# A hybrid trunk layer on one core: attention weights turned ahead of a projection, expert sums begun from ALPHA times h2, layer norms finished on VectorE

## The chip, the core and the metric

The kernel runs on one core of a Trainium2 chip. The metric is the time of one execution in microseconds (us), taken on the device. TensorE (PE in the profile) does the matrix products and transposes and writes PSUM; ScalarE (ACT), VectorE (DVE) and GpSimd (POOL) do the rest; SyncE (SP) issues nearly all DMAs. The engines are ordered by semaphores alone, and each runs its own list in order.

## What is computed

One layer for 1024 prompt rows and 8 sequences of 16 sample rows (1152 rows of width 1024, nine tiles of 128), all in float32:

```python
p = x @ w_in                                     # RWKV part and attention part
o_a, rwkv_state, shift = rwkv_branch(p_a, ...)
q, k, v = split_diff(p_b)                        # 4 heads, two 64-wide halves each
attn = softmax(half 0) - lam * softmax(half 1)   # scores with a distance bias, chunk-causal
o_b = diff_output(attn @ v)                      # RMS norm over 128, times subln * (1 - lam_init)
mix = concat([o_a, o_b]) @ w_out
h1 = layer_norm(ALPHA * x + mix)
h2 = layer_norm(ALPHA * h1 + mem_attend(h1, mk, mv, wq, wo))   # 256 memory rows, 4 heads
y = layer_norm(ALPHA * h2 + hier_moe(h2))        # 32 experts in 4 groups, top 2 of a group
```

layer_norm is (x - mean) / sqrt(var + 1e-5) * g + b. The prompt attends to the products of mem_prompt with mem_wk and mem_wv (outputs too), each sample sequence to its own cache.

## The kernel before

The program is a row of blocks; at the end of a block all engines meet, so a block ends with its last engine or the last DMA that SP waits for.

**attention_heads** (0 to 638 us). A loop over the four heads. TensorE makes queries and keys (six jobs of 1152 columns' thirds), values and turned keys, which leave through the two banks of `psT`; every use of a bank is a "job", counted by `pj_full` (filled by TensorE) and `pj_evac` (copied by ScalarE), and job j waits until job j-2 was copied. Then come ten units u (eight prompt blocks of growing width, two of samples). For each, VectorE adds the bias and takes the maximum (L319), ScalarE exponentiates (L414), VectorE combines both halves into `at` (L336, semaphore `at_ready`), TensorE turns it (L524), ScalarE copies it to `aT` (L421), and TensorE multiplies it with the values (L531, L538). In unit u TensorE runs scores(u+1) (L505), one third of a projection of an RWKV input block (L452), then the transposes and the product of u. Behind unit 9 come a root over all units, the scaling of `osb` (L355), its transposes (L555) and the copies into rows 4 + h of `mixT` (L434, L438); then the next head begins.

**rwkv** (638 to 1325 us) isn't touched.

**mix_norm_and_prompt_memory** (1333 to 1543 us). Nine tiles of mix product (L1437), the memory keys after the sixth, the memory values at the end (L1447), with `mem_wk` in the buffer `wq` and `mem_wv` in `wo`. LN1: VectorE sums, takes statistics and normalises; GpSimd multiplies by g and adds b (L1423, L1425). SP also clears y_rows, nine tiles, from a zeroed tile (L1396), and at the end loads `mem_wo` and stores `out_mem_v`, for which it waits.

**memory_and_router** (1543 to 1986 us). Per tile t: query product two tiles ahead (L1702), scores, softmax, values, one sample sequence beside it, output product (L1733), residual (L1951) and LN2, again with g and b on GpSimd (L1671, L1673), store of h2, and a tile later its transposes (L1709), router logits (L1715), the choice of experts on VectorE (choose) and ranks (L1726). One tile `r` holds h2. Tile 8 (samples) comes behind the loop.

**route** and **experts** (1986 to 2741 us). Tables, then 16 passes of two expert blocks: gathered h2 rows, products with w1 and w3 (L2271), sigmoid, product with w2 (L2281), times the gate, added into y_rows by an indirect DMA with accumulation. SP loads the weights and, in nine of the passes, a tile of h2 into `kept`.

**combine** (2741 to 2800 us). Loads y_rows, then per tile: ALPHA * h2 + y on VectorE (L2399), statistics (L2402), normalising on ScalarE (L2384), times g on GpSimd (L2373), plus b on GpSimd for even tiles (L2376) and on VectorE for odd ones (L2419), store.

Of the kernel before, what the change touches and what calls it, by code (L numbers as in the profile page):

```python
# [5 lines left out]
F32 = mybir.dt.float32  # L6
I32 = mybir.dt.int32
ALU = mybir.AluOpType
# [4 lines left out]
P = 128  # L13
# [86 lines left out]
def attention_heads(nc, xT, mixT, ident, fixed, pa_d, io):  # L100

    c = ExitStack()
    with c:
# [57 lines left out]
        NPROJ = 12  # L161
        JOBS = NPROJ + sum(groups) + 3
# [95 lines left out]
        def _(dve):  # L258
# [8 lines left out]
            dve.nop().then_inc(s_biased, 1)  # L267

# [92 lines left out]
        def _(act):  # L361
# [16 lines left out]

            act.nop().then_inc(pj_evac, 1)
# [7 lines left out]
            with act.Fori(0, HEADS) as h:  # L387
# [45 lines left out]
                for n in range(2):  # L433
                    nc.scalar.activation(mixT[:, ds(4 + h, 1), HALF * n:HALF * n + HALF].rearrange("p o t -> p (o t)"),  # L434
                                         bank(), ACT.Copy, scale=sub[:, 0:1]).then_inc(pj_evac, 1)
                src = bank()[:, 0:2 * P].rearrange("p (b i) -> p b i", i=32)[:, :, 0:DS]
                dst = mixT[:, ds(4 + h, 1), SEQ:T].rearrange("p o (b i) -> p (o b) i", i=DS)
                nc.scalar.activation(dst, src, ACT.Copy, scale=sub[:, 0:1]).then_inc(pj_evac, 1)  # L438
                assert job[0] == JOBS

        @block.tensor
        def _(pe):
            pe.nop().then_inc(proj_done, 1)
            pe.nop().then_inc(pv_done, 1)

# [15 lines left out]
            with pe.Fori(0, HEADS) as h:  # L461
# [10 lines left out]
                for n in range(2):  # L472
                    for q in range(3):
# [13 lines left out]
                pe.wait_ge(pj_evac, 1 + JOBS * h + 6)  # L487
# [30 lines left out]
                def weighted_values(u):  # L518
# [8 lines left out]

                    pe.wait_ge(pj_evac, 1 + JOBS * h + first_job[u] + groups[u])
# [16 lines left out]
                for u in range(10):  # L545
                    if u < 9:
                        scores(u + 1)
                        n = FIRST_BLOCKS + u // 3
                        project(HEAD_BLOCKS * h + n, u % 3, n % HEAD_BLOCKS, h + n // HEAD_BLOCKS)
                    weighted_values(u)  # L550
                pe.wait_ge(o_scaled, h + 1)
                for q in range(3):
                    o = bank()
                    for u in range(4 * q, min(4 * q + 4, 10)):
                        mm = nc.tensor.transpose(o[:, (u % 4) * P:(u % 4) * P + P], osb[:, u, :], ident[:])  # L555
                    mm.then_inc(pj_full, 1)
                assert job[0] == JOBS

            pe.wait_ge(pj_evac, 1 + JOBS * HEADS)
# [2039 lines left out]
```

## Time and profile before

| | us |
|---|---|
| median of 3 runs (2802.8 to 2809.38) | 2805.17 |
| the profiled run | 2801.4 |
| its span, first to last instruction | 2799.6 |
| TensorE busy in the span | 2286.9 (82%) |
| VectorE busy | 877.6 (31%) |
| ScalarE busy | 542.2 (19%) |
| GpSimd busy | 364.4 (13%) |

The page gives a busy time for each engine over the whole span. The stages have different limits, so a stage must be read by itself: by windows of the span (busy time and TensorE's granted clock, 1.00 is 2.4 GHz and 0.50 is 1.2 GHz), by the waits (who waited for whom), and by the timeline (each instruction or group with start, length, and in brackets the idle time before it with what ended it). Matrix products are listed with modelled ends that overlap the next start. PEld is the weight load, which runs beside PE.

### The profile page before, as it was taken

To read this page: it belongs to the slowest core of one execution; us is meant where nothing else is said; L and a number is where in the kernel's file an instruction comes from. 1 tells how busy PE (TensorE), PEld (TensorE's weight loads), DVE (VectorE), ACT (ScalarE), POOL (GpSimd) and SP (SyncE) were. 2 spreads that over 40 slices of the span, in tenths; PEclk is the share of its full clock that TensorE was granted. 3 is DMA by queue.
4 is the path that set the end of the run, shared out by engine and by line. 5 is a ranking of instruction groups with operands and counts; after the bars stand their busy time and mean duration, and the time that the engine had idled before them with its cause. 6 is when DMAs were issued, how large, how long until landed. Compare 5 with 4: busy or idle time off the path is not lost. (4 is left out here: it accounts for less than half of the span.)

```text
span 2799.6 us, 45366 instructions
## 1 busy us (share of the span) xinstructions
PE 2286.9 (82%) x18816; PEld 1708.1 (61%) x18816; DVE 877.6 (31%) x1874; ACT 542.2 (19%) x1253; POOL 364.4 (13%) x479
## 2 busy tenths in 40 slices
PE   7989898991766666676898899998499999999990
PEld 4656565651666556553343767674388787878870
DVE  1121313034676767764211022323311111111115
ACT  1232313132232323320000112121001101011112
POOL 4000000000211111100221001101301111111115
PEclk9999999995787888997999899999599999999995
DMA  5222212101000001000814322210599999999963
GB/s 177 58 61 55 62 45 62 30 24 57 15 15 16 15 16 29 2 4 16 335 59 155 129 68 69 68 53 23 208 316 346 351 339 348 344 340 326 328 209 142
DMA packets 201937, 372.02 MB, mean 133 GB/s; under 512 B 10833, under 2 KB 92881, under 8 KB 201554
## 3 DMA queue, kind: packets, MB, share of 16 engines
q1 hardware_dynamic: 192306, 335.53, 34.0%
q0 software_dynamic: 9504, 34.61, 4.7%
q8 instruction: 102, 1.67, 0.3%
q14 instruction: 25, 0.20, 0.0%
HBM read 318.07 MB, written 52.04 MB: 132 GB/s over the span
## 5 line engine op out<-in xcount | busy, mean ns | idle before, releaser
L2271 PEld LDWEIGHTS pH<-gathered_T,moe_w 128*128 128x128 f32 x4096 | 461.0, 192 | 7.2 <-issue 7.2
L2271 PE MATMUL pH<-gathered_T,moe_w 128*128 128x128 f32 x4096 | 461.0, 275 | 0.0
L452 PE MATMUL ps_proj<-xT,w_block 128*128 128x384 f32 x672 | 234.4, 503 | 17.1 <-DMA xT<-in_xT_ 10.6
L2281 PE MATMUL pY<-moe_w,hidden_T 128*128 128x512 f32 x512 | 230.3, 592 | 0.0
L452 PEld LDWEIGHTS ps_proj<-xT,w_block 128*128 128x128 f32 x672 | 127.5, 195 | 117.4 <-issue 21.3
L1154 PE MATMUL ps_rwkv<-x_transposed,y_level 64*64 64x64 f32 x1376 | 76.7, 273 | 133.1 <-DVE y_level L873 133.0
L2327 DVE TENSOR_TENSOR sigmoid<-sigmoid,pH 128x512 f32<-128x512 f32 x32 | 22.0, 687 | 450.0 <-ACT sigmoid L2315 450.0
L744 POOL TENSOR_TENSOR level_n<-grams,level_masks 128x256 f32<-128x256 f32 x104 | 87.5, 862 | 500.1 <-DVE grams L881 412.7
L1154 PEld LDWEIGHTS ps_rwkv<-x_transposed,y_level 64*64 64x64 f32 x1376 | 67.9, 184 | 137.0 <-issue 98.8
L2281 PEld LDWEIGHTS pY<-moe_w,hidden_T 128*128 128x128 f32 x512 | 92.3, 190 | 91.8 <-issue 91.8
L1702 PE MATMUL pS<-h_T,mem_wq 128*128 128x128 f32 x1152 | 133.1, 278 | 10.6 <-ACT h_T L1826 10.6
L1437 PE MATMUL ps_mix<-w_out,mixT 128*128 128x512 f32 x288 | 128.5, 609 | 13.5 <-DMA w_out<-in_w_out 13.5
L1702 PEld LDWEIGHTS pS<-h_T,mem_wq 128*128 128x128 f32 x1152 | 131.4, 194 | 12.9 <-ACT h_T L1826 12.9
L476 PE MATMUL psT<-xT,w_head 128*128 128x384 f32 x384 | 132.9, 510 | 1.6 <-ACT mixT L438 1.6
L319 DVE CUSTOM_DVE_ANT_0 scores<-psS,bias_prompt 128x128 f32<-128x128 f32 (+7 forms) x64 | 45.9, 755 | 227.5 <-PE psS L505 217.1
L1733 PE MATMUL pS<-mem_wo,mem_oT 128*128 128x512 f32 x256 | 112.0, 595 | 2.4 <-DVE mem_oT L1989 2.4
L476 PEld LDWEIGHTS psT<-xT,w_head 128*128 128x128 f32 x384 | 76.6, 201 | 57.0 <-issue 7.4
L2241 POOL DMA_INDIRECT y_rows<-expert_out,slots_to_scatter x32 | 51.4, 1605 | 460.0 <-DVE expert_out L2337 322.0
L2315 ACT ACTIVATE sigmoid<-pH 128x512 f32<-128x512 f32 x32 | 19.1, 597 | 469.8 <-PE pH L2271 469.8
L1437 PEld LDWEIGHTS ps_mix<-w_out,mixT 128*128 128x128 f32 x288 | 56.1, 196 | 84.6 <-issue 69.7
L2337 DVE TENSOR_SCALAR expert_out<-pY,gates 128x512 f32<-128x512 f32 x64 | 48.0, 751 | 179.2 <-PE pY L2281 179.2
L1733 PEld LDWEIGHTS pS<-mem_wo,mem_oT 128*128 128x128 f32 x256 | 48.0, 190 | 63.6 <-issue 57.4
(430 smaller groups left out, 3345.6 us busy)
## 6 DMA issues: line engine op xcount, KB each, us to landing
moe_w<-in_moe_w SPq DMA_DIRECT2D x96, 2048.0 KB, 14.4
mixT<-in_cache_mem_kT SPq DMA_DIRECT2D x8, 1024.0 KB, 6.3
cache_mem_v<-in_cache_mem_v SPq DMA_DIRECT2D x8, 1024.0 KB, 5.0
pa_tile<-pa_rows SPq DMA_DIRECT2D x8, 903.0 KB, 6.7
w_block<-in_w_in SPq DMA_DIRECT2D x14, 512.0 KB, 4.2
w_head<-in_w_in SPq DMA_DIRECT2D x12, 512.0 KB, 6.6
h<-h_rows SPq DMA_DIRECT2D x10, 512.0 KB, 3.4
xT<-in_xT_ SPq DMA_DIRECT2D x3, 1536.0 KB, 11.4
```

What stands on the lines that cost most here:

```text
L319: ins = nc.vector.tensor_tensor_reduce(S[:, u % 2, k, 0:w], psS[:, k, 0:w], tab, 1.0, -3e38, ALU.add, ALU.max, st[:, k:k + 1])
L452: mm = nc.tensor.matmul(psP[:, 0:CH], w[:, b, k, :], xT[:, k, CH * q:CH * q + CH], start=k == 0, stop=k == KT - 1)
L476: mm = nc.tensor.matmul(o[:, 0:CH], wh[:, k, n, :], xT[:, k, CH * q:CH * q + CH], start=k == 0, stop=k == KT - 1)
L744: nc.gpsimd.tensor_tensor(N[:, g, l % 2, :, :], G[:, g, :, 0, :], lmask[:, l:l + 1, :].broadcast_to([P, 4, CHUNK]), ALU.mult).then_inc(lev ...
L1154: mm = nc.tensor.matmul(ps[rows, 4 * g + 1, 64 * j:64 * j + 64], Y[rows, g, j, :], XT[rows, g, j, :], start=True, stop=True)
L1437: mm = nc.tensor.matmul(ps[:, j % 3, HALF * n:HALF * n + HALF], mixT[:, k, P * t:P * t + P], w[:, k, HALF * n:HALF * n + HALF], start=k == ...
L1702: mm = nc.tensor.matmul(pS[:, D + P * cb:D + P * cb + P], wq[:, k, P * cb:P * cb + P], hT[:, k, :], start=k == 0, stop=k == KT - 1)
L1733: mm = nc.tensor.matmul(pS[:, HALF * n:HALF * n + HALF], src[:, k, :], wo[:, k, HALF * n:HALF * n + HALF], start=k == 0, stop=k == KT - 1)
L2241: nc.gpsimd.indirect_dma_start(out=y_d, out_offset=bass.IndirectOffsetOnAxis(ap=gt[:, u:u + 1], axis=0), in_=y[:, u, :], in_offset=None, c ...
L2271: mm = nc.tensor.matmul(pH[:, u, z, P * n:P * n + P], w[:, u, k, P * n:P * n + P], xT[:, u, k, :], start=k == 0, stop=k == KT - 1)
L2281: mm = nc.tensor.matmul(pY[:, z, :], hT[:, u, k, :], w2[:, u, k, HALF * z:HALF * z + HALF], start=k == 0, stop=k == 3)
L2337: nc.vector.tensor_scalar(y[:, u, HALF * z:HALF * z + HALF], pY[:, z, :], gate[:, u:u + 1], None, ALU.mult).then_inc(y_c, 1)
```

## The change

- **Heads.** In unit u the transposes (`turn_weights`) stand ahead of the projection and the product behind it. The turning of a head's outputs moves from the head's end into the next head, between its queries and its keys: three more jobs there, three fewer at the end. Head 0 turns `osb`, which VectorE cleared; the last head's outputs are turned behind the loop. The result goes to row 3 + h of `mixT`.
- **LN1, LN2.** VectorE does the affine: (x - mean) * g while ScalarE takes the root, then times 1/root plus b. GpSimd has no part in it.
- **Expert sums.** y_rows isn't cleared in the mix stage. In the memory stage ScalarE makes ALPHA * h2 in two halves and SP stores them to y_rows; the experts add to that. `r` has two tiles, `kept` no h2, and combine takes no h2.
- **Loads.** `mem_wo` and `out_mem_v` are issued in the memory stage, ahead of ln2_g. VectorE normalises the last tile of h2 before it routes tile 7.
- **LN3.** VectorE does the affine as above; for tiles 2, 4, 6, 8 ScalarE makes the sum and the sum of squares, for the others VectorE takes bn_stats.

```diff
@@ attention_heads, ScalarE
+            def outputs(to, bank):
+                for n in range(2):
+                    nc.scalar.activation(to[:, HALF * n:HALF * n + HALF], bank(), ACT.Copy,
+                                         scale=sub[:, 0:1]).then_inc(pj_evac, 1)
...
                 for n in range(3):
                     nc.scalar.copy(qT[:, CH * n:CH * n + CH], bank()[:, 0:CH]).then_inc(pj_evac, 1)
+                outputs(mixT[:, ds(3 + h, 1), :].rearrange("p o t -> p (o t)"), bank)
@@ attention_heads, TensorE
                 for n in range(2):
+                    if n:
+                        pe.wait_ge(o_scaled, h + 1)
+                        turn_outputs(bank)
                     for q in range(3):
                         o = bank()
...
                     if u < 9:
                         scores(u + 1)
+                    turn_weights(u)
+                    if u < 9:
                         n = FIRST_BLOCKS + u // 3
                         project(HEAD_BLOCKS * h + n, u % 3, n % HEAD_BLOCKS, h + n // HEAD_BLOCKS)
                     weighted_values(u)
-                pe.wait_ge(o_scaled, h + 1)
-                for q in range(3):
...
+            pe.wait_ge(o_scaled, 1 + HEADS)
+            turn_outputs(last_bank)
@@ mix stage, SP and VectorE
-            sp.wait_ge(kv_mm, 8)
-            sp.dma_start(wo[:], io["mem_wo"]).then_inc(wo_in, 16)
-            sp.wait_ge(kv_c, 8)
-            sp.dma_start(io["out_mem_v"], mv[:]).then_inc(kv_out, 16)
...
+                link(nc.vector.scalar_tensor_tensor(r[:, u, :], r[:, u, :], st[:, u, 0:1], g[:], ALU.subtract,
+                                                    ALU.mult))
                 dve.wait_ge(root, j + 1)
                 link(nc.vector.reciprocal(st[:, u, 4:5], st[:, u, 3:4]))
+                nc.vector.scalar_tensor_tensor(r[:, u, :], r[:, u, :], st[:, u, 4:5], b[:], ALU.mult,
+                                               ALU.add).then_inc(h_ready, 1)
@@ memory stage, SP, ScalarE and VectorE
             load_keys(0)
             load_values(0)
+            sp.dma_start(wo[:], io["mem_wo"]).then_inc(wo_in, 16)
+            sp.dma_start(io["out_mem_v"], mv[:]).then_inc(mv_out, 16)
             sp.dma_start(g[:], io["ln2_g"].broadcast_to([P, D])).then_inc(w_in_, 16)
...
+            def sum_rows(t):
+                act.wait_ge(r_ready, t + 1)
+                if t >= 1:
+                    act.wait_ge(y0_out, 32 * t)
+                for n in range(2):
+                    ins = nc.scalar.activation(y0[n], r[:, t % 2, HALF * n:HALF * n + HALF], ACT.Copy, scale=ALPHA)
+                ins.then_inc(y0_made, 1)
...
+            residual(PT)
+            normalise(PT)
             take_logits(PT - 1)
             choose(PT - 1)
             take_ranks(PT - 1)
-            residual(PT)
-            normalise(PT)
@@ combine, ScalarE and VectorE
+            for t in range(NT):
+                if t % 2 == 0 and t // 2 < len(BY_ACT):
+                    row_sums(t // 2)
+                deviation(t)
+                if t % 2 == 0 and t // 2 < len(BY_ACT):
+                    row_squares(t // 2)
...
             for t in range(NT):
-                sums(t)
-                shift(t)
-                if t > 1 and t % 2 == 0:
-                    offset(t - 1)
+                spread(t)
+                if t % 2 == 0 and t // 2 < len(BY_ACT):
+                    mean(t // 2)
+                apply(t)
```

In combine, `row_sums(n)` and `row_squares(n)` are one pass of ScalarE each over tile BY_ACT[n] = 2, 4, 6, 8 (Copy and Square with accum_out), row_squares waits for `mean(n)` of VectorE, and mean(n) waits for row_sums(n). `deviation(t)` is the root, `spread(t)` the variance, and `apply(t)` the affine in two scalar_tensor_tensor around the reciprocal.

## Rows read from the trace of the kernel before

**Rows 1.** Windows: stretch and length, busy of PE, PEld, DVE, ACT, POOL, granted clock, DMA

```profile
341.00:344.00 3.00, 2.49 (x10) 1.69 (x10) 0.00 (x0) 1.73 (x3) 0.00 (x0) 0.50 1.10 322
...
2050.00:2730.00 680.00, 676.92 (x4611) 551.79 (x4610) 90.61 (x126) 73.46 (x110) 95.01 (x152) 1.00 0.94 325
...
640.00:1325.00 685.00, 431.31 (x8160) 369.00 (x8160) 449.10 (x778) 182.64 (x379) 87.54 (x104) 0.80 0.07 19
```

**Rows 2.** Waits in the heads: who waited for whom, us in total, times, longest

```profile
PE psO L531 <- ACT attn_T L421: 19.9, 32, 0.7
...
PE psT L524 <- DVEq L338: 3.7, 4, 0.9
```

**Rows 3.** Timeline (start, us, instruction) of TensorE in units 0 and 5 of head 1

```profile
251.84 0.70 PE L505 MATMUL psS<-kT,qT 64*128 64x256 f32 x4 [1.10 <-DVEq L323]
252.47 5.43 PE L452 MATMUL ps_proj<-xT,w_block 128*128 128x384 f32 x16
...
300.14 0.82 PE L524 MATMUL psT<-ident,attn 128*128 128x128 f32 x6
301.69 1.60 PE L531 MATMUL psO<-v_tok,attn_T 128*128 128x128 f32 x12 [0.73 <-ACT attn_T L421]
```

**Rows 4.** Timeline of VectorE in units 0 and 5 of head 1

```profile
253.15 0.35 DVE L336 SCALAR_TENSOR_TENSOR attn<-scores,softmax_stats 128x128 f32<-128x128 f32 x1
...
294.27 1.02 DVE L336 SCALAR_TENSOR_TENSOR attn<-scores,softmax_stats 128x768 f32<-128x768 f32 x1
...
295.65 1.09 DVE L319 CUSTOM_DVE_ANT_0 scores<-psS,bias_prompt 128x896 f32<-128x896 f32 x1 [0.37 <-DVE attn L336]
```

**Rows 5.** Timeline at the start of head 0 and between heads 1 and 2

```profile
53.22 31.12 PE L476 MATMUL psT<-xT,w_head 128*128 128x384 f32 x96
...
58.58 0.48 ACT L400 COPY qT<-psT 128x384 f32<-128x384 f32 x1 [2.99 <-PE psT L476]
...
335.73 0.38 PE L538 MATMUL psO<-v_tok,attn_T 128*32 128x128 f32 x2
...
344.07 34.24 PE L476 MATMUL psT<-xT,w_head 128*128 128x384 f32 x96 [0.55 <-ACT mixT L438]
...
352.55 0.48 ACT L400 COPY qT<-psT 128x384 f32<-128x384 f32 x1 [7.14 <-PE psT L476]
```

**Rows 6.** Timeline at the end of the mix stage, and one issue's time to landing

```profile
1526.48 0.59 ACT L1486 COPY mem_v<-ps_memory 128x512 f32<-128x512 f32 x1 [6.28 <-PE ps_memory L1447]
...
1543.60 0.81 SPq L1610 DMA_DIRECT2D h<-h_rows  x2
...
out_mem_v_rows<-mem_v SPq DMA_DIRECT2D x1, 1024.0 KB, 16.0
```

**Rows 7.** Timeline at the start of the memory stage

```profile
1550.64 16.67 PE L1702 MATMUL pS<-h_T,mem_wq 128*128 128x128 f32 x128 [1.16 <-ACT h_T L1826]
...
1560.44 0.18 DVE L1967 CAST numbers<-iota_int 128x36 f32<-128x36 int32 x1 [56.99 <-DMA router_bias<-in_b_expert]
...
1569.45 14.56 PE L1702 MATMUL pS<-h_T,mem_wq 128*128 128x128 f32 x128 [1.27 <-ACT h_T L1826]
...
1589.01 1.22 DVE L1971 TENSOR_REDUCE mem_stats<-pS 128x4 f32<-128x1024 f32 x1 [28.23 <-PE pS L1748]
```

**Rows 8.** Timeline at the end of the memory stage

```profile
1963.40 1.21 DVE L1951 SCALAR_TENSOR_TENSOR h<-h,pS 128x1024 f32<-128x1024 f32 x1
...
1972.65 1.97 PE L1709 MATMUL pM<-ident,h 128*128 128x128 f32 x8 [9.96 <-POOL h L1673]
```

**Rows 9.** Instructions on out_rows in the last stage: durations in ns (min/median/max), first and last start

```profile
L2402 DVE BATCH_NORM_STATS2 bn_stats<-out_rows x18: 675/685/695, 2746.1 to 2788.6; 128x6 f32<-128x512 f32 x18
L2399 DVE SCALAR_TENSOR_TENSOR out_rows<-h_kept,expert_sums x9: 1217/1226/3250, 2744.8 to 2784.9; 128x1024 f32<-128x1024 f32 x9
L2384 ACT ACTIVATE out_rows<-out_rows,ln_stats x9: 1240/1241/1242, 2748.6 to 2790.5; 128x1024 f32<-128x1024 f32 x9
...
L2376 POOL TENSOR_TENSOR out_rows<-out_rows,ln_b x5: 2337/2341/2346, 2752.4 to 2794.3; 128x1024 f32<-128x1024 f32 x5
```

More of the change, by code:

```diff
@@ L432, in _, with last_bank @@
                 nc.scalar.activation(rst[:, 1, :], rst[:, 0, :], ACT.Sqrt).then_inc(rms_sqrt, 1)
[L433 to L438, printed above, removed]
-                assert job[0] == JOBS
+                assert job[0] == JOBS
+            last_job = [0]
+            def last_bank():
+                j = last_job[0]
+                last_job[0] += 1
+                act.wait_ge(pj_full, JOBS * HEADS + j + 1)
+                return psT[:, j % 2, :]
+            outputs(mixT[:, 3 + HEADS, :], last_bank)
         @block.tensor
@@ L444, in _, with turn_outputs @@
             pe.nop().then_inc(pv_done, 1)
+            def turn_outputs(bank):
+                for q in range(3):
+                    o = bank()
+                    for u in range(4 * q, min(4 * q + 4, 10)):
+                        mm = nc.tensor.transpose(o[:, (u % 4) * P:(u % 4) * P + P], osb[:, u, :], ident[:])
+                    mm.then_inc(pj_full, 1)
             def project(n, q, b, turn):
@@ L1640, in _ @@
                     store(t - 1)
+                    store_sum_rows(t - 1)
                 if t + 2 < DB:
@@ L2394, in link @@
                 dve.wait_ge(ch, n[0])
-            def sums(t):
-                dve.wait_ge(y_in[t], 16)
-                link(nc.vector.scalar_tensor_tensor(r[:, t, :], h[:, t, :], ALPHA, ya[:, t, :], ALU.mult,
-                                                    ALU.add))
-                for k in range(2):
-                    ins = nc.vector.bn_stats(bn[:, t, k, :], r[:, t, HALF * k:HALF * k + HALF])
-                link(ins)
-                link(nc.vector.bn_aggr(st[:, t, 0:2], bn[:, t].rearrange("p n s -> p (n s)")))
-                link(nc.vector.tensor_scalar(st[:, t, 2:3], st[:, t, 1:2], LN_EPS, None, ALU.add))
-                dve.nop().then_inc(var, 1)
@@ L2422, in _, with spread @@
-            dve.wait_ge(h2_in, 16 * (NT + 2))
+            def spread(t):
+                if t in BY_ACT:
+                    dve.wait_ge(squares, BY_ACT.index(t) + 1)
+                    V.tensor_scalar(st[:, t, 0:1], st[:, t, 6:7], -1.0, None, ALU.mult)
+                    link(V.tensor_scalar(st[:, t, 2:3], st[:, t, 7:8], 1.0 / D, LN_EPS, ALU.mult, ALU.add))
+                else:
+                    dve.wait_ge(y_in[t], 16)
+                    for k in range(2):
+                        ins = V.bn_stats(bn[:, t, k, :], r[:, t, HALF * k:HALF * k + HALF])
+                    link(ins)
+                    link(V.bn_aggr(st[:, t, 0:2], bn[:, t].rearrange("p n s -> p (n s)")))
+                    link(V.tensor_scalar(st[:, t, 2:3], st[:, t, 1:2], LN_EPS, None, ALU.add))
+                dve.nop().then_inc(var, 1)
@@ new lines, in mean, with apply @@
+            def mean(n):
+                t = BY_ACT[n]
+                dve.wait_ge(total, n + 1)
+                V.tensor_scalar(st[:, t, 6:7], st[:, t, 5:6], -1.0 / D, None, ALU.mult).then_inc(mean_known, 1)
+            def apply(t):
+                link(V.scalar_tensor_tensor(r[:, t, :], r[:, t, :], st[:, t, 0:1], g[:], ALU.subtract, ALU.mult))
+                dve.wait_ge(root, t + 1)
+                link(V.reciprocal(st[:, t, 4:5], st[:, t, 3:4]))
+                V.scalar_tensor_tensor(r[:, t, :], r[:, t, :], st[:, t, 4:5], b[:], ALU.mult,
+                                       ALU.add).then_inc(ready, 1)
```

187 lines of the change are left out of this document (93 added, 94 removed).

## The prediction

> **What bounds the kernel now.** I read the views in this order. First the busy times by stretch, for where TensorE has gaps. In the expert stage it has none: 676.92 us busy of 680 at a granted clock of 1.00 [rows 1], though nine loads of h2 run in that stretch. Work taken out of that stage gives nothing. The RWKV stage (640 to 1325) isn't touched by the diff. So the gain has to come from the heads, from the seam between the two memory blocks, from the end of the memory stage and from the last stage. Second, for the heads, the waits: TensorE waits 32 times, 19.9 us in total, for the copy of the turned attention weights (L531 <- L421) and 3.7 us for the last unit's weights [rows 2]. Third the timeline, for the order in one unit [rows 3, 4], between two heads [rows 5], at the seam [rows 6, 7], at the end of the memory stage [rows 8], and the instructions of the last stage [rows 9].
>
> **Heads, part 1: turning ahead.** Before, TensorE runs scores(u+1), a projection of 5.3 us, the transposes of unit u, waits for ScalarE's copy, then multiplies. After, the transposes come ahead of the projection, which covers the copy. In the row of unit 5 six transposes start at 300.14 and the product at 301.69 [rows 3]: 1.55 us. Six transposes at their pitch of 0.11 need 0.66, so 0.89 is free time; the view calls 0.73 of it idle, 0.16 more per place. Nine of ten units in each of four heads have this: 36 x (19.9/32 + 0.16) = 28.2 us. The wait ahead of the last unit's transposes goes as well, since its exponentials no longer queue behind a late copy: 3.7 + 4 x 0.16 = 4.3 us. A new wait comes in unit 0: TensorE is through with scores(1) at 252.47, but the weights are combined only at 253.15 + 0.35 [rows 3, 4], about 253.6 with the semaphore; the projection used to hide that. 4 x 1.1 = 4.5 us. Behind this wait stand the projection and everything else of the head, so it counts in full. Net **28.0 us**.
>
> Does the chain through VectorE and ScalarE become late instead? From the transposes of unit u on: scores to VectorE 0.2, two biased maxima at 896 wide 2 x 1.1 + 0.4, two exponentials of about 1.0 + 0.2, combining 0.5 + 1.15 (next to 1.02 at 768 wide): some 6.8 us; at 1024 wide about 7.4 [rows 4]. TensorE needs 0.7 + 5.3 + 1.5 and the next scores of 0.9 to 1.9 [rows 3]: 8.4 to 9.4. At least 1 us is left, so I cost it at nothing.
>
> **Heads, part 2: outputs turned inside the next head.** Before, from the last product of a head (335.84, the second of the two from 335.73) to the next head's first projection (344.07) pass 8.2 us [rows 5]: square sums, a root, scaling, transposes, three evacuations. The clock meanwhile falls to 0.50 [rows 1], and the first projection job is copied 8.48 us after its start (344.07 to 352.55) where the first head's takes 5.36 (53.22 to 58.58) [rows 5]: 3.1 us more. After, TensorE goes on with three query jobs, some 15 us, under which root and scaling (5 us) disappear. Then come ten transposes in three jobs on two PSUM banks, each waiting for an evacuation: 0.43 of transposes, then ScalarE's 0.48 and twice 0.69 in turn before key job 0 finds its bank free; my walk gives 2.15 us. Bounds: 1.1 (the transposes alone) and 3.6 (nothing overlaps). Three seams: 3 x (8.2 + 3.1 - 2.15) = 27.5. Head 0 now turns a cleared buffer, 2.15 for nothing; the last head's tail stays as it was. Net **25.3 us**. The clearing of the buffer lies in VectorE's idle time ahead of the first products.
>
> **Mix stage.** The stage ends when ScalarE copied the last piece of mem_v at 1527.07; then out_mem_v is issued behind the 4 MB of mem_wo and lands 16.0 us later, and the next block starts at 1543.60 [rows 6]. Both DMAs move into the memory stage, so it starts at about 1527.6: **16.0 us**. The nine clears of y_rows and GpSimd's affine go; VectorE gets 2 x 1.22 for 0.81 per tile there, under 14 us of products: nothing. Moved past on SP: mem_wo and out_mem_v (5 MB) now stand ahead of ln2_g, ln2_b, both router biases, cache set 1 and h1 tile 2. The biases were in at 1560.44, 16.8 us into the block, and VectorE's first real work is at 1589.01, 45.4 us in [rows 7]. The same 5 MB took 16.0 us at the seam, so the biases come at 33, in time; tile 2 follows at about 36 and is wanted at 46. Cost nothing, bound 16. mem_wo itself is wanted 70 us in.
>
> The first query product ran 16.67 us where the second took 14.56 [rows 7], its clock lower after 21 us without work. After, the idle time is still about 5 us. Idle time of 4.7 us between heads already brought 0.50 [rows 1, 5], so I give it no gain; the bound is 2.1.
> The Trainium skill (TensorE: Matmul & The Clock Gate, Part 1: The HAM clock gate) says that the throttled state is the default and that activity releases it. By that rule too the first product starts slow and the sum keeps its 0 here; a chip that stayed at its upper level would add the 2.1.
>
> **Memory loop.** TensorE bounds it. VectorE's normalise grows by 1.6 us per tile (two scalar_tensor_tensor of 1.22 for one tensor_scalar of 0.81) and delays the next maxima, whose results have some 8 us to spare; GpSimd's two passes go. The new waits in residual() are on stores and transposes a whole tile old. ScalarE's two copies per tile (1.2 us) and the sum-row stores lie in its idle time; on SP they hold the next keys back by some 3 us of about 40. The last turn of the loop has no query product to hide under, so there 0.5 us is lost. **End of the stage:** before, TensorE idles 9.96 us until 1972.65 for residual, normalise and GpSimd's passes of tile 8, which VectorE begins at 1963.40, behind the routing of tile 7 [rows 8]. After, VectorE does tile 8 first. Its chain of 1.22 + 1.29 + 0.6 + 1.22 + 0.2 + 1.22 ends near 1960.5, so routing of tile 7 starts 2.6 us later, and the transposes of tile 8 follow it directly: 9.96 - 2.6 = 7.3. With the 0.5 lost above, which everything inherits, and the root's latency now covered (0.4): **7.3 us**.
>
> **Experts.** 0, as above. **Last stage.** Before, VectorE starts at 2744.8 and GpSimd ends at 2794.3 + 2.34 [rows 9]. After, five tiles cost 2 x 0.65 + 0.25 + 0.2 + 2 x 1.27 + 0.2 = 4.55, four tiles whose sums ScalarE makes 3.3; a scalar_tensor_tensor costs its median 1.22, not the 3.25 beside GpSimd. 5 x 4.55 + 4 x 3.3 = 36.0. ScalarE needs 2 x 1.45 + 0.4 per 7.9 us. New wait: in tile 0 the mean of tile 2 stands ahead of apply, and it waits for that tile's load (about 2747.5) and one pass of 1.24 + 0.2: 2.6 us late. 2744.8 + 36.0 + 2.6 = 2783.4 for 2796.6: **13.3 us** (bounds 10 and 16).
>
> **Sum.** 28.0 + 25.3 + 16.0 + 7.3 + 13.3 = 89.9 us. The profiled run took 2801.4 (span 2799.6), 3.8 below the median 2805.17 of runs from 2802.8 to 2809.38. So 2711.5 for its like, and **2715 us** as the median.
>
> **Rivals.** (a) The sum holds in all stages: 0.75; 2705 to 2727 by the bounds. (b) The weights arrive late after all, as the exponentials of unit u+1 lag: then the 28.0 of turning ahead goes, 2743; against it stands the slack of at least 1 us worked out above. 0.06. (c) The load queue decides at the start of the memory stage: if the biases or tile 2 come as late as 5 MB plus all the rest at half the rate seen, up to 16 us return, 2731. 0.07. (d) A piece does less than it says, the last stage first: if ScalarE's passes or the loads hold VectorE, 8 to 12 us return, 2725. 0.05. (e) **Slower:** denser work costs TensorE its clock in the heads. Granted 0.80 is seen in the RWKV stage [rows 1]; the heads hold some 540 us, and at 0.86 they lose 540/0.86 - 540 = 88 us, about the whole gain; at 0.80 they lose 135 and the kernel takes 2850. It decides from 0.86 down. Against it: 680 us of denser work at 1.00 [rows 1]. 0.03. (f) ScalarE reloads a table around each squaring in the last stage: root and square alternate there, and a load lasted 1.28 us at the top of that stage. Eight loads are 10.3 us; ScalarE then fills some 6 of 7.9 us, most of it hidden, so 1 to 4 us, at most 10: 2719. 0.04.
> The Trainium skill (ScalarE: Activation LUTs, Table sets: the hidden batching unit) says that functions are loaded by set and that a change of set costs a load, with copy among the cheap functions in every set. By that rule (f) hangs on whether root and square share one.
>
> **How the numbers follow.** Forecast 2715. The range 2703 to 2731 holds (a), (c), (d), (f) and leaves out (b), (e) and a little of (a) on either side, together under 0.2. A difference under 0.2% (5.6 us) couldn't be told from no change here. Only (e) ends above it: faster 0.96, same 0.01, slower 0.03.
>
> **What would show it.** L531's waits for L421 gone but for the last unit of each head, and a wait of about 1.1 us ahead of the first transposes; no idle of 4.7 us between heads, and query jobs all 5.2 us; the gap at the seam about 4 us until the first transposes; the routing block about 7 us nearer to the last query product; TensorE without gaps in the experts as before; the last stage about 42 us instead of 55. Wrong if a granted clock under 0.9 stands in the heads, or if a wait of TensorE for DMA shows in the first 50 us of the memory stage.

## The result, and the profile after

The changed kernel takes **2710.15 us** (median of runs from 2707.56 to 2715.72) where the kernel before takes 2803.99 (2801.5 to 2809.38) beside it: a ratio of **0.9666**, 95% interval 0.9643 to 0.9688. The forecast was 2715 with a range of 2703 to 2731. The profiled execution took 2712.4 us, its span is 2710.6 for 2799.6: 89.0 us less, where the sum said 89.9. That the two agree so well is partly luck, as the stages show.

Both kernels by stage, in busy times by stretch (stretch and length, busy of PE, PEld, DVE, ACT, POOL with their instructions, granted clock, DMA share, GB/s). Each stretch runs from the first DMA issue of a stage to that of the next: heads, RWKV, mix, memory, routing with experts, last stage. First the kernel before:

```profile
0.00:638.11 638.11, 563.53 (x2804) 367.47 (x2804) 131.63 (x401) 171.55 (x508) 33.76 (x125) 0.96 0.21 63
638.11:1333.21 695.10, 431.31 (x8160) 369.00 (x8160) 449.10 (x778) 182.96 (x379) 87.85 (x105) 0.80 0.07 19
1333.21:1543.60 210.39, 185.10 (x432) 82.18 (x432) 34.62 (x63) 8.54 (x21) 43.16 (x19) 0.94 0.49 187
1543.60:1986.21 442.61, 390.36 (x2504) 298.52 (x2504) 113.39 (x395) 85.52 (x207) 44.46 (x30) 0.95 0.19 64
1986.21:2741.45 755.24, 716.64 (x4916) 590.94 (x4916) 107.38 (x170) 79.30 (x119) 115.80 (x186) 0.97 0.93 320
2741.45:2799.60 58.15, 0.00 (x0) 0.00 (x0) 41.44 (x67) 14.28 (x19) 39.42 (x14) 0.50 0.40 162
```

The changed kernel:

```profile
0.00:590.01 590.01, 550.46 (x2814) 364.51 (x2814) 132.45 (x402) 182.22 (x511) 33.77 (x125) 0.97 0.23 68
590.01:1282.14 692.13, 440.47 (x8160) 377.23 (x8160) 449.05 (x778) 182.74 (x379) 85.88 (x105) 0.78 0.07 19
1282.14:1475.99 193.85, 184.87 (x432) 82.35 (x432) 49.60 (x72) 8.64 (x21) 0.00 (x0) 0.97 0.40 152
1475.99:1910.72 434.73, 390.62 (x2504) 298.90 (x2504) 121.61 (x404) 94.88 (x225) 2.08 (x12) 0.96 0.25 88
1910.72:2664.92 754.20, 716.49 (x4916) 590.81 (x4916) 107.38 (x170) 79.30 (x119) 115.78 (x186) 0.97 0.91 314
2664.92:2710.60 45.68, 0.00 (x0) 0.00 (x0) 33.23 (x59) 12.23 (x26) 0.00 (x0) 0.50 0.52 207
```

The differences are 48.1, 3.0, 16.5, 7.9, 1.0 and 12.5 us. Predicted were 53.3, 0, 16.0, 7.3, 0 and 13.3. The heads gave five less, and the RWKV stage, which the diff doesn't touch, gave three. GpSimd is gone from the mix and the last stage.

**Heads.** The waits of TensorE in the heads (who waited for whom, us, times, longest; the window ends at 580 us, short of the last head's end), to be held against [rows 2]:

```profile
PE psS L532 <- DVEq L324: 4.4, 4, 1.1
PE psT L551 <- DVEq L339: 3.9, 4, 1.1
...
PE psO L567 <- ACT attn_T L432: 2.1, 3, 0.7
```

The 32 waits for the turned weights of units 0 to 7 are gone, and so are unit 8's. Only the last unit still waits, 0.7 us in each head (L567). The predicted new wait is there (L551 for L339, up to 1.1). The timeline of TensorE in head 1 shows what the sum didn't have, in unit 0, and below it unit 5 [rows 3]:

```profile
237.36 0.49 PE L532 MATMUL psS<-kT,qT 64*128 64x128 f32 x4 [0.70 <-ACT k_tok L417]
238.97 0.70 PE L532 MATMUL psS<-kT,qT 64*128 64x256 f32 x4 [1.11 <-DVEq L324]
240.82 0.47 PE L551 MATMUL psT<-ident,attn 128*128 128x128 f32 x1 [1.15 <-DVEq L339]
241.08 8.32 PE L476 MATMUL ps_proj<-xT,w_block 128*128 128x384 f32 x16
249.24 0.38 PE L560 MATMUL psO<-v_tok,attn_T 128*128 128x128 f32 x2
...
281.85 0.87 PE L551 MATMUL psT<-ident,attn 128*128 128x128 f32 x6
282.56 5.33 PE L476 MATMUL ps_proj<-xT,w_block 128*128 128x384 f32 x16
287.72 1.50 PE L560 MATMUL psO<-v_tok,attn_T 128*128 128x128 f32 x12
```

The same sixteen records of a projection take 5.33 us in unit 5 and 8.32 behind the three short waits of unit 0. The granted clock of that stretch (columns as above) is 0.64, and 1.00 in the next unit; of its two levels, 1.2 and 2.4 GHz, the lower one holds for most of it:

```profile
241.10:249.20 8.10, 8.10 (x17) 4.47 (x17) 1.77 (x8) 1.36 (x5) 0.00 (x0) 0.64 0.88 231
250.70:256.00 5.30, 5.30 (x20) 3.18 (x19) 2.24 (x8) 1.68 (x5) 0.00 (x0) 1.00 0.10 37
```

Between two heads the idle time of [rows 5] is gone, the query jobs run at full clock, and the sequence that turns the outputs takes 203.39 - 201.13 = 2.26 us (predicted 2.15):

```profile
185.55 15.75 PE L503 MATMUL psT<-xT,w_head 128*128 128x384 f32 x48
201.13 1.93 PE L467 MATMUL psT<-ident,o_units 128*128 128x128 f32 x10
203.39 15.75 PE L503 MATMUL psT<-xT,w_head 128*128 128x384 f32 x48 [0.34 <-ACT mixT L383]
```

**Memory stage**, its start and its end [rows 7, 8]:

```profile
1479.89 1.94 PE L1719 MATMUL pT<-ident,h 128*128 128x128 f32 x8 [4.77 <-DMA h<-h_rows]
...
1482.99 15.97 PE L1736 MATMUL pS<-h_T,mem_wq 128*128 128x128 f32 x128 [1.16 <-ACT h_T L1860]
...
1506.48 0.18 DVE L2020 CAST numbers<-iota_int 128x36 f32<-128x36 int32 x1 [52.57 <-DMA router_bias<-in_b_expert]
...
1896.32 0.63 PE L1760 MATMUL pS<-hot_before,cols_of_sequence 128*128 128x32 f32 x2 [5.40 <-DVE both_hot L1972]
...
1897.19 1.95 PE L1743 MATMUL pM<-ident,h 128*128 128x128 f32 x8
```

TensorE now waits 4.77 us at the seam, for the load of the first tile of h1; the prediction had about 4. The biases are in 30.5 us into the stage (predicted 33), 14 us ahead of VectorE's first real work. The transposes of tile 8 follow the ranks of tile 7 without idle time.

**Last stage** [rows 9]. VectorE starts as far behind the first load as before (3.3 us), then stands still for ScalarE's first sum:

```profile
2669.81 0.15 DVE L2467 TENSOR_SCALAR ln_stats<-ln_stats 128x1 f32<-128x1 f32 x1
2672.47 1.06 ACT L2424 ACTIVATE row_scratch<-out_rows 128x1024 f32<-128x1024 f32 x1 [24.37 <-DMA out_rows<-y_rows]
...
2673.64 1.28 ACT L2436 ACT_TABLE_LOAD   x1
2673.65 0.15 DVE L2474 TENSOR_SCALAR ln_stats<-ln_stats 128x1 f32<-128x1 f32 x1 [3.69 <-ACT row_scratch L2424]
2673.72 1.28 DVE L2478 SCALAR_TENSOR_TENSOR out_rows<-out_rows,ln_stats,ln_g 128x1024 f32<-128x1024 f32 x1
```

### The profile page after: what moved, and what is told of

It reads as the page before. It is cut to its first block and busy times, and to the rows that moved or that the text cites. A ratio compares the mean times of both kernels' runs of the same rounds, so it can differ in the third digit from the quotient of the medians.

```text
span 2710.6 us, 45391 instructions
## 1 busy us (share of the span) xinstructions
PE 2282.9 (84%) x18826; PEld 1713.8 (63%) x18826; DVE 893.3 (33%) x1885; ACT 560.0 (21%) x1281; POOL 237.5 (9%) x428
## 5 line engine op out<-in xcount | busy, mean ns | idle before, releaser
L1736 PE MATMUL pS<-h_T,mem_wq 128*128 128x128 f32 x1152 | 132.4, 278 | 10.6 <-ACT h_T L1860 10.6
L1736 PEld LDWEIGHTS pS<-h_T,mem_wq 128*128 128x128 f32 x1152 | 130.7, 194 | 12.9 <-ACT h_T L1860 12.9
L503 PE MATMUL psT<-xT,w_head 128*128 128x384 f32 x384 | 125.9, 488 | 1.4 <-ACT mixT L383 1.4
```

The costliest lines, as they stand in the source:

```text
L503: mm = nc.tensor.matmul(o[:, 0:CH], wh[:, k, n, :], xT[:, k, CH * q:CH * q + CH], start=k == 0, stop=k == KT - 1)
L1736: mm = nc.tensor.matmul(pS[:, D + P * cb:D + P * cb + P], wq[:, k, P * cb:P * cb + P], hT[:, k, :], start=k == 0, stop=k == KT - 1)
```

## Experiments

The three sets of runs (1 to 4, 5 to 8, 9 to 12) ran on three chips, where the median of the kernel before was 2805.94, 2811.15 and 2808.49 us. So ratios are compared across sets, and the size of an effect is read from the stage it sits in, in one profiled execution per kernel. Even there something else moves: the first query job of head 0, ahead of which nothing was edited, starts anywhere from 51.6 to 54.8 us. All kernels but the eighth start from the changed kernel.

**1. Undo turning ahead.** In all units:

```diff
-                    turn_weights(u)
                     if u < 9:
                         n = FIRST_BLOCKS + u // 3
                         project(...)
+                    turn_weights(u)
```

> The transposes of the attention weights stand behind the projection again in all units; all else as in the changed kernel. Theory: in the changed kernel TensorE waits 1.15 us for the weights of unit 0, and the projection right behind it runs 7.95, 8.32, 6.79 and 7.73 us in the four heads where the kernel before has 6.77, 5.43, 6.45 and 5.43 (granted clock 0.64 to 0.69 in that stretch), 6.7 us in all that the prediction did not count. So turning ahead is worth 28.0 - 6.7 = 21.3 us: the heads get some 21 us longer, about 2731 us. Rival: turning ahead is worth its predicted 28.0 us and the 6.7 us belong to something else: 2738 us.

Measured: 2738.21 us, ratio 0.9752 (0.9729 to 0.9776); the heads are 26.1 us longer, 0.9 of it ahead of the first query job. That lies nearer to the rival's 28, but both had the parts wrong. I split a head at its third scores. From the first scores to the third the four heads take 8.55, 10.19, 10.23 and 8.55 us here, and 11.82, 12.19, 10.65 and 11.59 in the changed kernel: there turning ahead *costs* 8.7. From the third scores to the last product they take 76.92 or 76.93 here and 68.46 there: it brings 8.47 per head, 33.9 us, where the prediction had 29.4 for this part (32 x 0.78 + 4.3).

**2. Undo it in unit 0 alone.**

```diff
+                    if u == 0:
+                        project(...)
                     turn_weights(u)
-                    if u < 9:
+                    if 0 < u < 9:
                         project(...)
```

> Only unit 0 of each head has its projection ahead of the transposes again; units 1 to 8 turn ahead. Theory (the new wait of unit 0 costs its own 1.1 us and also takes TensorE's clock down for the projection behind it): 4 x 1.1 of waits and 6.7 of slow projections go, 4 x 0.5 for the copy of the first turned weights come back: 9 us less, some 2701 us, with unit 0's projections between 5.4 and 6.8 us. Rival (the clock falls there of itself, because of the waits of 0.70 and 1.11 ahead of the first two scores, which stay): only 4.5 - 2.0 = 2.5 us less, some 2708 us, projections of unit 0 still 7 to 8 us.

Measured: 2701.74 us, ratio 0.9623 (0.96 to 0.9646), heads 7.2 us shorter. First to third scores: 10.20, 8.55, 8.54 and 8.55. One projection in four is slow instead of all. The rival, which let the clock fall in any case, is out. That is 10.4 us less; behind the third scores 3.2 come back (69.27 for 68.46), mostly a new wait of 0.74 per head for the weights of unit 1.

**3. Fill the wait with work.**

```diff
                 def turn_weights(u):
+                    if u == 0:
+                        for k in range(3):
+                            nc.tensor.matmul(psO[:, 0:CH], ident[:], xT[:, k, 0:CH], start=True, stop=True)
                     pe.wait_ge(at_ready, 10 * h + u + 1)
```

> As the changed kernel, but TensorE multiplies three times 128x128 by 128x384 into an unused result (1.0 us of work) while it waits for the weights of unit 0, in every head; nothing reads that result. Theory (it is the gap in TensorE's work that takes the clock down): the start of the transposes stays where it is, and the projection behind them runs 5.4 to 6.8 us as in the kernel before: 6 to 7 us less, some 2704 us. Rival (the clock falls for the two waits ahead of the scores, whatever happens in this one): no change, 2710 us, or up to 1 us more per head if the filler delays the transposes.

Measured: 2708.99 us, ratio 0.9654 (0.9629 to 0.9678); heads 3.7 us shorter, though 1.4 us more passed ahead of the first query job: from first to third scores it is 5.1 us. TensorE's timeline in head 2:

```profile
370.52 0.70 PE L532 MATMUL psS<-kT,qT 64*128 64x256 f32 x4 [1.11 <-DVEq L324]
371.15 2.20 PE L548 MATMUL psO<-xT,ident 128*128 128x384 f32 x6
373.19 0.27 PE L554 MATMUL psT<-ident,attn 128*128 128x128 f32 x1
373.30 5.33 PE L476 MATMUL ps_proj<-xT,w_block 128*128 128x384 f32 x16
```

The three products are six records and last 2.04 us until the transposes, not 1.0; so these start 373.19 - 370.52 = 2.67 us behind the second scores, where they start 1.85 behind them in the changed kernel. I sized the filler wrongly, and 0.8 us per head of the gain went into that. But the projection runs in 5.33 us in three heads of four. In head 1 the filler itself ran slowly (3.68), and the projection took 5.48. It is the third gap in TensorE's work that makes the slow clock certain.

**4. Outputs turned at the head's end again**, with the numbering of the jobs that goes with it:

```diff
-                    if n:
-                        pe.wait_ge(o_scaled, h + 1)
-                        turn_outputs(bank)
...
                     weighted_values(u)
+                pe.wait_ge(o_scaled, h + 1)
+                turn_outputs(bank)
```

> The outputs of a head are turned at its own end again, behind root and scaling; the rest as in the changed kernel. Theory: three seams with 8.2 us without a projection and 3.1 us of slow clock come back, three turn sequences of 2.3 us and the useless first one go: 25.3 us by the prediction, with the measured 2.27 for its 2.15 24.8 us, some 2735 us; the first query job behind each seam runs some 8.4 us again. Rival (the seam was worth less, since the clock of the next head's start recovers by itself or the four turn sequences in the next head cost more than their 2.3 us): 15 to 18 us, some 2727 us.

Measured: 2744.25 us, ratio 0.9774 (0.9746 to 0.9803), more than either expected. Within the heads it is 20.9 us. From the last product of a head to the first scores of the next pass 60.32, 60.42 and 60.30 us for three times 52.13, so the seams are worth 24.7 us. Head 0 loses its useless sequence (2.3) and unit 0 happens to be 1.6 us less slow. The span is 30.2 us longer, though: 5.7 of the rest lie in the RWKV stage (run 8) and 3.8 in the memory stage, 3.5 of them in the last turn of its loop.

That turn has no query product and leaves TensorE idle for 4.18 us; the clock falls, and when it comes back differs from kernel to kernel with the same code. The timeline of TensorE there, in the changed kernel:

```profile
1849.97 2.47 PE L1749 MATMUL pS<-w_router,mixT 128*128 128x36 f32 x16
1852.27 3.82 PE L1822 MATMUL pM<-mem_probs_T,mem_v 128*128 128x128 f32 x32
```

and in the kernel of run 1, as in most of the others:

```profile
1872.11 3.47 PE L1749 MATMUL pS<-w_router,mixT 128*128 128x36 f32 x16
1875.38 6.28 PE L1822 MATMUL pM<-mem_probs_T,mem_v 128*128 128x128 f32 x32
```

The memory stage takes 434.7 us with the one and 438.5 with the other. The kernel before shows the same two: 442.6 us in its profile, where the router product of that turn ran in 1.87 us, and 446.9 with run 8's padding, where it ran in 3.47. Each kernel was profiled once, so whether this goes by the kernel or by the execution isn't shown. Early recovery against early, the memory stage gave 7.9 us; late against late, 8.4.

**5. Loads back in the mix stage.**

```diff
+            sp.wait_ge(kv_mm, 8)
+            sp.dma_start(wo[:], io["mem_wo"]).then_inc(wo_in, 16)
+            sp.wait_ge(kv_c, 8)
+            sp.dma_start(io["out_mem_v"], mv[:]).then_inc(kv_out, 16)
```

> The load of mem_wo and the store of mem_v stand at the end of the mix stage again; all else as in the changed kernel. Theory: the next block waits for the landing of the store again, 16.0 us, and the first query product behind the longer idle time runs 16.67 us instead of 15.97: some 17 us more, 2727 us, all of it between the last copy of mem_v and the second query product; the memory stage behind that keeps its length. Rival (the 5 MB ahead of keys, values and biases hold something back in the memory stage, so that part of the 16 us was paid there): 8 to 12 us more, 2718 to 2722 us, with the memory stage shorter than the changed kernel's 434.7 us by the difference.

Measured: 2728.5 us, ratio 0.9706 (0.9679 to 0.9733). The mix stage takes 210.2 us for 193.8, the first query product 16.39 for 15.97, and the memory stage 438.6, like the 438.5 of most kernels that have the 5 MB in it. So the theory holds: 16.4 us at the seam, and nothing that shows for the load queue. The whole span grew by only 12.9 us, since the RWKV stage took 7.0 less in this profile and the last turn of the memory loop 3.5 more.

**6. Routing of tile 7 first again.**

```diff
-            residual(PT)
-            normalise(PT)
             take_logits(PT - 1)
             choose(PT - 1)
             take_ranks(PT - 1)
+            residual(PT)
+            normalise(PT)
```

> VectorE routes tile 7 before residual and normalise of tile 8 again; the affine stays on VectorE. Theory: ranks of tile 7 come 1.6 us earlier (5.40 back to 3.78 us of waiting), but the transposes of tile 8 wait behind them for 1.22 + 1.29 + 0.6 + 1.22 + 0.2 + 1.22 us of VectorE, some 6.8 us in all from the ranks on: 5.2 us more, about 2715 us. Rival (the gain at the end of the memory stage came from taking GpSimd's two passes of 1.2 us or more off the chain, and the order matters little): 1 to 2 us more.

Measured: 2715.16 us, ratio 0.9656 (0.9642 to 0.9671). The ratio can't tell 5 us from none here; the timeline of TensorE can:

```profile
1893.72 0.64 PE L1760 MATMUL pS<-hot_before,cols_of_sequence 128*128 128x32 f32 x2 [3.79 <-DVE both_hot L1972]
...
1901.36 1.97 PE L1743 MATMUL pM<-ident,h 128*128 128x128 f32 x8 [6.58 <-DVE h L2016]
```

From the last output product of tile 8 (1871.89) to the last ranks (1913.26) pass 41.37 us, in the changed kernel 36.20 (1872.87 to 1909.07): 5.2 us for the order, as the theory had it.

**7. The first mean later**, in the last stage:

```diff
                 deviation(t)
+                if t == 0:
+                    row_sums(0)
...
                 apply(t)
+                if t == 0:
+                    mean(0)
```

(and neither at its old place).

> In the last stage the first sum of ScalarE (tile 2) and its mean on VectorE stand behind the root and the affine of tile 0; later ones as they were. In the changed kernel VectorE idles 3.69 us there, until ScalarE has summed tile 2 at 2673.65, where the prediction had 2.6. Theory: that idle time goes but for 0.2, 3.5 us less, last stage 42.2 us for 45.7, some 2706.5 us. Rival (ScalarE then is late with the squares of tile 2, or the 1.28 us of its table load, which now lie beside a pass of VectorE, come onto the path): 0 to 2 us less.

Measured: last stage 42.1 us for 45.7, all of the 3.6; the table load now comes at the top of the stage, long before its use. The whole kernel takes 2710.35 us, ratio 0.9637 (0.9613 to 0.9661): the 0.1% drowns in the scatter of the median.

**8. The code of the RWKV stage moved, in the kernel before.**

```diff
             pe.wait_ge(pj_evac, 1 + JOBS * HEADS)
+            for n in range(10):
+                mm = nc.tensor.transpose(psT[:, 0, 0:P], ident[:], ident[:])
+            mm.then_inc(proj_done, 1)
+            for n in range(3):
+                pe.nop().then_inc(proj_done, 1)
```

> The kernel before, with ten more transposes of the identity into an unused result and three empty instructions on TensorE behind the last head, so that the code of the RWKV stage lies as far on as in the changed kernel. In the kernel before, and in the one with outputs turned at the head's end, TensorE stands still in the RWKV stage four times without a wait that the profile shows (L1177, 14.3 us, up to 5.0), in the changed kernel and the other three runs only twice (L1213, 7.1 to 8.7 us), though no line of that stage differs. Theory (what counts is where the code of the stage lies): two stalls of together 7 to 9 us instead of 14.3, the stage 4 to 7 us shorter than 695.1 us, and with up to 1.5 us for the additional work the kernel 3 to 6 us faster than before. Rival (the stalls come from what ran in the heads): 14.3 us as before, the kernel 0 to 1.5 us slower.

Measured: 2804.42 us for 2811.15, **ratio 0.9973** (0.9962 to 0.9983): more work, and less time. The RWKV stage takes 690.3 us for 695.1. The waits of TensorE (us, times, longest) that the trace can put down to nothing, in that stage: the kernel before,

```profile
PE ps_rwkv L1177 <- issue: 14.3, 4, 5.0
```

the same with the padding,

```profile
PE ps_rwkv L1182 <- issue: 7.7, 2, 3.9
```

the changed kernel,

```profile
PE ps_rwkv L1213 <- issue: 8.2, 2, 4.3
```

and run 4, whose code ahead of the stage is as long as that of the kernel before:

```profile
PE ps_rwkv L1189 <- issue: 14.4, 4, 4.9
```

They come at the same product in two places, 131 us apart. In the kernel before these are two pairs, 4.8 + 2.1 and 5.0 + 2.3 us; with the padding one stall of each pair is left, 3.8 and 3.9. The two kernels with the shorter code (before, run 4) have four stalls, all twelve others two, of 7.1 to 8.7 us together, whatever their heads do. So this part of the RWKV stage's gain comes with the longer code and not with what the change is for. How the code's length does it is open. The rest of the padded kernel's profile isn't shorter (heads 641.0 us for 638.1, memory stage 446.9 for 442.6): the 4.8 us are the stage's, and the ratio is that of 8 runs against 12. The Trainium skill (Advanced Engine Details and Errata, ISA Cache) says that an engine's instructions are cached in few, large lines. Stalls that keep their place in the loop and move with the code would fit that; no run here looks at the cache.

**9. One turning ahead of each key job.**

```diff
-                    if n:
-                        pe.wait_ge(o_scaled, h + 1)
-                        turn_outputs(bank)
                     for q in range(3):
+                        if n:
+                            if q == 0:
+                                pe.wait_ge(o_scaled, h + 1)
+                            turn_output(bank, q)
```

> The three jobs that turn the outputs of the head before stand one ahead of each key job, not all three ahead of the first, with ScalarE's copies in the same order. In the changed kernel the sequence takes 2.27 us from its first transpose to the first key product (201.13 to 203.39), of which ten transposes at their pitch need 1.1. Theory (the rest are waits for a PSUM bank, as in the prediction's walk, and a key job of 5.2 us in between hides them): 4 x 1.1 = 4.4 us less in the heads, 2706 us. Rival (the cost lies in the transposes themselves and in starting each job): 0 to 1.5 us less.

Measured: 2711.25 us, ratio 0.9648 (0.9634 to 0.9663). Nothing is gained: from the last product of a head to the next first scores 52.27 us for 52.13. (The heads are 0.9 us shorter, but 1.7 of that lies ahead of the first query job.) TensorE's timeline:

```profile
205.43 0.60 PE L472 MATMUL psT<-ident,o_units 128*128 128x128 f32 x4
206.16 5.43 PE L514 MATMUL psT<-xT,w_head 128*128 128x384 f32 x16
211.43 0.38 PE L472 MATMUL psT<-ident,o_units 128*128 128x128 f32 x2
212.16 5.43 PE L514 MATMUL psT<-xT,w_head 128*128 128x384 f32 x16 [0.35 <-ACT kT L419]
```

Each small job takes 0.73 us until the next projection, where four transposes need 0.44; and the third still waits for a bank. The theory falls: the 2.26 us weren't waits that other work hides. What I had called the transposes alone (1.1) isn't to be had this way.

**10. Projection ahead of the second scores.**

```diff
-                    if u < 9:
+                    if 0 < u < 9:
                         scores(u + 1)
+                    if u <= 1:
+                        project(...)
+                    if u == 0:
+                        scores(1)
                     turn_weights(u)
-                    if u < 9:
+                    if 1 < u < 9:
                         project(...)
```

> In each head the projection of unit 0 stands ahead of the second scores and the projection of unit 1 ahead of its transposes; units 2 to 8 turn ahead. Theory (TensorE's gaps of 1.11 us ahead of the second scores and 1.15 us ahead of the transposes are both hidden, and with them the fall of the clock): from the first scores of a head to the third some 7.8 us in every head, without the 10.20 that one head in four still had with the projection behind the second scores; from there on 69.3 us instead of 68.46: some 46.2 - 31.2 - 3.4 = 11.6 us less than in the changed kernel, 2699 us. Rival (the third scores and the turned weights of unit 1 come late instead, because VectorE and ScalarE get the second scores 5 us later): 1.5 to 3 us more per head than that, 2705 to 2711 us.

Measured: 2708.37 us, ratio 0.9651 (0.9636 to 0.9665); heads 7.9 us shorter, 1.6 of it ahead of the first query job: the edit itself brought 6.2, not 11.6. From first to third scores 7.87 us in all four heads, as expected, and no slow projection in any. Behind them 70.6 us instead of 69.3. TensorE's timeline in head 1:

```profile
241.76 0.92 PE L532 MATMUL psS<-kT,qT 64*128 64x384 f32 x4 [0.28 <-DVEq L324]
243.15 5.43 PE L476 MATMUL ps_proj<-xT,w_block 128*128 128x384 f32 x16 [0.48 <-ACT pa_row L368]
...
251.78 0.55 PE L551 MATMUL psT<-ident,attn 128*128 128x128 f32 x3 [0.75 <-DVEq L339]
```

The projection waits for ScalarE, which evacuates the last one behind the exponentials of unit 1, and unit 2's weights come 0.75 us late. The rival had that lateness right, and nearly its size: 2.1 us per head more than in the changed kernel, 1.3 more than the theory had. What the edit brings is no more than run 2's 7.2.

**11 and 12. Together:** runs 2, 9 and 7, and runs 10, 9 and 7.

> Three edits together on the changed kernel: unit 0's projection ahead of its transposes, the turning of the outputs spread between the key jobs, the first mean of the last stage behind the affine of tile 0. If they add up: 7.2 + 4.4 + 3.5 = 15.1 us less, 2695 us, a ratio of 0.961 to the kernel before. If the turning costs nothing less: 2699.5 us.

> The same three edits, but with unit 0's projection ahead of the second scores and unit 1's ahead of its transposes. If they add up: 11.6 + 4.4 + 3.5 = 19.5 us less, 2691 us, a ratio of 0.9595 to the kernel before; if the second scores then come too late for VectorE and ScalarE, 2695 to 2701 us.

Measured: 2704.57 us, ratio 0.9632 (0.9617 to 0.9647), and 2706.67 us, ratio **0.9627** (0.9611 to 0.9642). The second lies some 0.4% below the change as given (0.9666), with intervals that just don't meet; the one edit of run 2 comes as far (0.9623). They don't add up to the 15 and 19.5 us expected, since run 9's edit gives nothing and run 10's about half of what was expected. Runs 10 and 7 without it weren't tried.

## Why the prediction was right, and which steps weren't

The total came within 1 us by luck: three terms were too large, by 2.7, 2.7 and 0.8 us, while two gave 0.5 and 0.6 more than they were given, and 4.0 us came from stages that had a zero. By its steps:

- **Turning ahead, 28.0 us; measured 25.3.** Two errors in opposite directions. From the third scores on a head got 8.5 us shorter (77.0 to 68.46 on average), 34.2 us in all instead of 29.4: a unit saves 0.88 us early (7.70 to 6.82 from scores to scores) and 1.05 late (10.06 to 9.01), where I took 0.78, from a mean wait that holds unit 0's 0.35 too. In unit 0, first to third scores, the sum had +1.4 us and +8.9 came (37.4 to 46.2). With an undisturbed clock it would be some 9.2 us per head, by my estimate (3.46 to the transposes, 0.26, 5.17 for the projection, 0.31), against 8.54: +2.6. The other **6.2 us are slow clock** around the new wait. It isn't chance of this pair: the stretch took 44.6 to 46.5 us over the four heads in the six kernels with all three waits, and 35.8 to 39.0 in the five with the first two. The prediction costed the wait at its own length and "everything else of the head" behind it at full speed. That is the step that failed. Rival (e) had a falling clock, but for the heads as a whole, through denser work; it came at one place, through sparser work. The prediction's sign of being wrong, a granted clock under 0.9 in the heads, stands there (0.64), though the heads as a whole have 0.97.
- **Chain through VectorE and ScalarE in time: right.** Rival (b) is out.
- **Outputs in the next head, 25.3; measured 22.6.** The seams gave 25.0 (60.31, 60.80 and 60.28 us from last product to first scores, now three times 52.13) for 27.5. The 3.1 us of slow clock were read at the costliest of the three: from the first query job to the first scores the three heads took 2.6, 3.1 and 2.6 us more than head 0's 49.34. The turn took 2.26 for 2.15, with its surroundings 2.4 in head 0 and 2.5 in the others, and of the 8.2 us without a projection 0.3 stayed.
- **Seam, 16.0; measured 16.5**, run 5 16.4. Biases and loads in time: rival (c) is out. The first query product took 15.97 for 16.67, where the second takes 14.56: it still started slow, as the prediction had it. The 0.7 is no gain to count on, since the product took 15.96 to 17.49 in the other kernels with the short idle time. The throttled state as the default, which the Trainium skill states (TensorE: Matmul & The Clock Gate, Part 1: The HAM clock gate), agrees with that. TensorE's wait for a DMA in the first 50 us, a sign of being wrong by the letter, is the one of 4.77 us that the prediction itself expected.
- **Memory stage, 7.3; measured 7.9.** The order is worth 5.2 (run 6). From the last output product to the last ranks 44.8 us became 36.2, 8.6 in all; the start gave 0.7, and the last turn of the loop lost 1.4 where I had 0.5. TensorE's idle time in that turn grew by only 0.24 (3.94 to 4.18); the rest of the 1.4 is the clock, which came back a little later than in the kernel before.
- **Last stage, 13.3; measured 12.5.** The wait is what was mis-sized: VectorE waited 3.69 us for 2.6. The rest of its work took 35.6 us for 36.0, although each pass of the affine took 1.28 for the 1.22 I took. ScalarE loads one table for the whole stage. So root and square need no change of set, and rival (f) is out. That fits the Trainium skill (ScalarE: Activation LUTs, Table sets: the hidden batching unit), which says that functions come in sets and a load is due when the set changes. No piece fell short by the 8 us of rival (d) either.
- **Not counted: RWKV, 3.0 us**, and 1.0 in the routing and experts (753.8 to 756.5 us over my runs, so that is scatter). Run 8 took 4.8 us off the RWKV stage with code that moves on by this much. In the changed kernel the stalls are 6.1 us shorter, but TensorE's work in the stage took 9.2 longer (440.47 for 431.31 us busy, granted clock 0.78 for 0.80); why its clock differs is open. With the code as long as that of the changed kernel or longer the stage took 685.1 to 693.3 us, so the 3.0 of one pair of profiles is no exact figure.

## What to carry to other kernels

Where a reordering leaves TensorE a new wait near others, cost the work behind it at the lower clock too, and look for a piece that can stand in the gap: a new wait of 1.1 us, the third in a row, took 1.6 us more of slow clock per head here. A place costs more than its wait: here a unit got 0.9 to 1.05 us shorter where the waits were 0.62 on average. Read it from start to start of the instructions around it. A part of a few us is settled in its own stage; the total scatters by more, and a stage that nobody edited can move, here together with the length of the code ahead of it.

## What was new about the chip

**Short gaps are enough.** First to third scores of a head, all kernels:

| waits of TensorE ahead | heads with slow clock | us |
|---|---|---|
| 0.70 + 1.11 + 0.62 to 1.15 (changed, runs 4 to 7, 9) | 24 of 24 | 10.6 to 12.2 (9.2 undisturbed, an estimate) |
| 0.70 + 1.11 (before, runs 1, 2, 8, 11) | 8 of 20 | 10.1 to 11.7 (8.5 undisturbed) |
| 0.70 (runs 10, 12) | 0 of 8 | 7.87 |

In 9 of the 24 heads, and in 5 of the 20, the second scores already ran slowly, ahead of any third wait: up to 1.23 us for 0.70, as in the last head of the changed kernel,

```profile
502.96 1.23 PE L532 MATMUL psS<-kT,qT 64*128 64x256 f32 x4 [1.11 <-DVEq L324]
```

and the third wait is then the shorter one, since slow scores fill part of it. Of the heads that came through the first two waits at full clock, all 15 slowed down behind the third, and 3 of 15 without it.

The prediction looked only at idle times of 4.7 us and more. The Trainium skill (TensorE: Matmul & The Clock Gate, A second HAM failure mode: psum-queue depth-cycling) tells of another kernel whose clock swings because of micro-idles between groups of matmuls; the trace agrees, with 1.4 to 3 us lost behind each such group of waits in the changed kernel.

**The moment of recovery varies** by some 3.5 us from one kernel's profile to the next with the same code there (434.7 or 438.5 us of memory stage, 442.6 or 446.9 in the kernel before), which alone is over 0.1% of the kernel.

**Code position goes with time.** With the 23 more instructions of run 8 (ten transposes with their ten weight loads, three empty ones) half of the unexplained stalls left a stage of 690 us, and a kernel that does more work was 0.27% faster.
